# Hybrid attention block on eight cores: new instruction orders, and slice 0 of x and its weights in two transfers

**Profiler page.** How to read it: one execution, slowest core, us unless ns; L and a number is a source line. 1 busy time by engine, 2 the same in 40 slices (tenths; PEclk the granted TensorE clock), 3 DMA queues, 4 the chain that set the end, 5 groups by cost and what they waited for, 6 DMA issues and landing times.

```text
span 218.4 us, 3574 instructions; the slowest of 8 cores (214.5 to 218.4 us)
## 1 busy us (share of the span) xinstructions
PE 194.1 (89%) x1126; PEld 128.0 (59%) x1126; DVE 87.8 (40%) x165; ACT 69.5 (32%) x152; POOL 43.6 (20%) x61
## 2 busy tenths in 40 slices
PE   7269999989999999999999589999999999776773
PEld 7147876846767777665754353454546696423451
DVE  0178994377636567622325462154320001214101
ACT  2394640377130437531227622230410016000100
POOL 5142766566004001300004630100000000100000
PEclk9757999999999999999999999999999999969997
DMA  5999999516969962992499952999959990999911
GB/s 112 260 326 323 363 332 338 206 42 210 303 227 251 296 254 96 309 303 90 183 299 291 341 213 63 314 270 323 330 197 284 294 362 30 294 287 312 350 75 48
DMA packets 8401, 53.49 MB, mean 245 GB/s; under 512 B 1088, under 2 KB 1472, under 8 KB 2368
## 3 DMA queue, kind: packets, MB, share of 16 engines
q1 hardware_dynamic: 7808, 52.47, 75.1%
q10 hardware_dynamic: 576, 0.81, 1.3%
HBM read 53.01 MB, written 0.26 MB: 244 GB/s over the span
## 4 chain that ended last, share of the span: by engine, by line
PE 75%; DMA 12%; DVE 5%; issue 4%; ACT 2%; DVEq 0%; SPq 0%; ACTq 0%
PE PS L1094 10%; PE PS L1098 9%; PE PS L1100 9%; PE PS L1099 9%; PE PS L1048 8%; DMA ring<-wst 8%; PE PS L1246 7%; PE PS L1106 4%; PE PS L1062 4%; DMA xw_sb<-xw 4%; PE PS L1088 2%; PE PS L1228 2%; PE PS L1053 2%; PE PS L1260 2%; PE PS L1057 2%
## 5 line engine op out<-in xcount | busy, mean ns | idle before, releaser
L1098 PE MATMUL PS<-kv_hi,hT_hi 128*128 128x512 f32 x64 | 27.3, 427 | 6.4 <-DVE hT_lo L771 6.4
L1099 PE MATMUL PS<-kv_lo,hT_hi 128*128 128x512 f32 x64 | 26.3, 411 | 0.0
L1100 PE MATMUL PS<-kv_hi,hT_lo 128*128 128x512 f32 x64 | 26.2, 410 | 0.0
L486 POOL TENSOR_SCALAR st<-st 128x4 f32<-128x4 f32 (+3 forms) x12 | 4.4, 366 | 105.4 <-DVE st L937 49.6
L1094 PE MATMUL PS<-ring,ho 128*64 128x512 f32 x96 | 23.0, 602 | 0.0
L1048 PE MATMUL PS<-ring,ho 128*64 128x256 f32 x160 | 19.0, 384 | 0.0
L1098 PEld LDWEIGHTS PS<-kv_hi,hT_hi 128*128 128x128 f32 x64 | 12.7, 198 | 9.7 <-issue 7.0
L918 DVE TENSOR_REDUCE st<-PS 128x1 f32<-128x512 f32 x12 | 8.3, 692 | 21.8 <-PE PS L1196 13.2
L689 ACT ACTIVATE Pr<-PS,st 128x512 f32<-128x512 f32 x12 | 8.2, 686 | 26.9 <-DVE st L918 25.1
L487 POOL TENSOR_TENSOR st<-st,half_pow 128x4 f32<-128x4 f32 (+3 forms) x12 | 15.4, 1285 | 1.8
L1048 PEld LDWEIGHTS PS<-ring,ho 128*64 128x64 f32 x160 | 10.8, 136 | 7.0 <-issue 2.4
(11 more groups left out here) (228 smaller groups left out, 300.6 us busy)
## 6 DMA issues: line engine op xcount, KB each, us to landing
ring<-wst SPq DMA_DIRECT2D x45, 1024.0 KB, 12.0
xw_sb<-xw SPq DMA_DIRECT2D x4, 512.0 KB, 9.5
ring<-xw SPq DMA_DIRECT2D x2, 1024.0 KB, 14.7
misc_sb<-misc SPq DMA_DIRECT2D x1, 800.0 KB, 17.3
late_sb<-late ACTq DMA_DIRECT2D x1, 384.0 KB, 7.4
xr_sb<-xr ACTq DMA_DIRECT2D x1, 256.0 KB, 2.7
out<-acc SPq DMA_DIRECT2D x4, 64.0 KB, 2.0
w_sb<-w ACTq DMA_DIRECT2D x1, 128.0 KB, 8.9
```

What stands on the lines that cost most here:

```text
L1098: pe.matmul(o, s[0], m[0], start=start, stop=False)
L1099: pe.matmul(o, s[0], m[1], start=False, stop=False)
L1100: return pe.matmul(o, s[1], m[0], start=False, stop=stop)
```

**Starting point.**

- time, median of 3 runs: 219.94 us
- profiled execution, its own time: 220.63 us
- its span on the slowest core: 218.4 us
- spans of the 8 cores: 214.5 to 218.4 us
- TensorE busy: 194.1 us (89%)
- VectorE, ScalarE, GpSimd busy: 87.8, 69.5, 43.6 us
- moved by DMA: 53.49 MB, mean 245 GB/s

**Task.**

```python
h = rms_norm(x, norm_g)
aq, ak, av, ag, bq, bkv, bbg, bg, cu, cg, mg = split(h @ w_in)
oa = rms_norm(diff_attention(rms(aq), rms(ak), av, lam), a_subln_g) * (1 - lam_init)
ya = (oa * silu(ag)) @ w_branch[0]
ob = nsa_attention(...)          # compressed, selected and window keys, 3 gates from bbg
yb = (ob * silu(bg)) @ w_branch[1]
oc = pool_mixer(cu, c_w, c_scale)   # trailing means over 2, 4, 8, 16 positions
yc = (oc * silu(cg)) @ w_branch[2]
g = sigmoid(mg)                     # three gates per channel
out = x + (g[0] * ya + g[1] * yb + g[2] * yc) @ w_out
```

**Patch.** The item order of STREAM and the step lists of all four engines are new. Slice 0 of x and of the sw weights comes as two transfers, each with a semaphore of its own, in place of one; the steps "x 0" and "ssq 0" wait only for that of x, "split sw 0" for that of the weights. In "kv sw 0" the four high by high products are issued first, waiting only for the high halves, and then the other eight, waiting for the low halves. The diff, with the middle of the lists cut:

```diff
-STREAM = """ag.0 bq.0 bq.1 aq.0 cmp.0 bg.0 ag.1 aq.1 ak.0 bg.1 cg.0 cg.1 ph.0 ak.1 mg0.0 mg0.1 mg0.2 mg0.3 ph.1 mg1.0 mg1.1 mg1.2 ph.2 mg1.3
-    ph.3 cu.0 mg2.0 cu.1 mg2.1 mg2.2 mg2.3 xt.0 xt.1 wb2.0 wb2.1 av.0 av.1 wb0.0 wb1.0 wb1.1 wb0.1 wo.0 wo.1 wo.2 wo.3""".split()
+STREAM = """bq.0 bq.1 ag.0 cmp.0 aq.0 ag.1 bg.0 aq.1 ak.0 cg.0 bg.1 ph.0 ak.1 cg.1 mg0.0 mg0.1 ph.1 mg0.2 ph.2 mg0.3 mg1.0 ph.3 mg1.1 cu.0
+    mg1.2 mg1.3 mg2.0 cu.1 mg2.1 mg2.2 mg2.3 xt.0 xt.1 wb2.0 av.0 wb2.1 av.1 wb1.0 wb1.1 wb0.0 wb0.1 wo.0 wo.1 wo.2 wo.3""".split()
 PE_ORDER = """
-    kv sw 0, kv sw 1, kv sw 2, kv sw 3, kv sw 4, bbg, kv sw 5, own bq.0, osum, own bq.1, sums, kv sw 6, kv sw 7, rrow, own ag.0,
+    kv sw 0, kv sw 1, kv sw 2, kv sw 3, kv sw 4, bbg, own bq.0, kv sw 5, osum, own bq.1, sums, kv sw 6, kv sw 7, rrow, own ag.0,
...
-    mg2.1, own mg2.2, px 0, own mg2.3, px 1, px 2, cw, gtr cg, px 3, own wb2.0, pva, own wb2.1, otr, own wb1.0, own wb1.1,
-    own wb0.0, mtr 0, own wb0.1, mtr 1, own wo.0, own wo.1, own wo.2, own wo.3
+    pt 3, own mg2.2, gtr cg, px 0, px 1, px 2, own mg2.3, px 3, cw, own wb2.0, pva, own wb2.1, own wb1.0, own wb1.1, otr, own wb0.0,
+    mtr 0, own wo.0, own wb0.1, mtr 1, own wo.1, own wo.2, own wo.3
 ACT_ORDER = """
-    split sw 0, ssq 0, ssq 1, x 0, split sw 1, split sw 2, x 1, x 2, ssq 2, split sw 3, x 3, ssq 3, x 4, ssq 4, split sw 4, split sw 5,
+    x 0, split sw 0, split sw 1, x 1, ssq 0, ssq 1, x 2, split sw 2, ssq 2, x 3, ssq 3, x 4, split sw 3, ssq 4, split sw 4, x 5, ssq 5,
...
 DVE_ORDER = """
-    split sw 0, x 0, x 1, split sw 1, x 2, split sw 2, x 3, x 4, split sw 3, split sw 4, split sw 5, x 5, x 6, consts, split sw 6,
+    x 0, split sw 0, x 1, split sw 1, split sw 2, x 2, x 3, split sw 3, x 4, split sw 4, consts, x 5, split sw 5, x 6, x 7, split sw 6,
...
-            for i in range(len(PARTS)):
+            sp.dma_start(xw[:, 0, 0:SEQ], xw_in[:, 0:SEQ]).then_inc(x0_loaded, 16)
+            sp.dma_start(xw[:, 0, SEQ:2 * SEQ], xw_in[:, SEQ:2 * SEQ]).then_inc(xw_loaded[0], 16)
+            for i in range(1, len(PARTS)):
                 xw_part(i)
...
-                    act.wait_ge(xw_loaded[part(a)], 16)
+                    act.wait_ge(xw_loaded[part(a)] if a else x0_loaded, 16)
...
+                    if (a, k) == ("sw", 0):
+                        pe.wait_ge(hi_done, u + 1)
+                        pe.wait_ge(hT_hi_done, k + 1)
+                        s = [[h[:, k, t * P:(t + 1) * P] for h in (hT_hi, hT_lo)] for t in range(NT)]
+                        for t in range(NT):
+                            pe.matmul(PS[:, t, :], s[t][0], m[0], start=True, stop=False)
+                        pe.wait_ge(lo_done, u + 1)
+                        pe.wait_ge(hT_lo_done, k + 1)
+                        for t in range(NT):
+                            pe.matmul(PS[:, t, :], s[t][0], m[1], start=False, stop=False)
+                            ins = pe.matmul(PS[:, t, :], s[t][1], m[0], start=False, stop=False)
+                        ins.then_inc(used_kv, 1)
+                        continue
```

More of the change, by code:

```diff
@@ L21 @@
 ITEM = 2048
 PE_ORDER = """
-    kv sw 0, kv sw 1, kv sw 2, kv sw 3, kv sw 4, bbg, kv sw 5, own bq.0, osum, own bq.1, sums, kv sw 6, kv sw 7, rrow, own ag.0,
-    qtr bq, own ag.1, ktr sw 0, cmp 0, ktr sw 1, cmp 1, ktr sw 2, own aq.0, own bg.0, ktr sw 3, own aq.1, cmp 2, cmp 3, sc 4, own cg.0,
-    own bg.1, qtr aq, kv ak 0, sc 5, pt 4, kv ak 1, sc 6, own cg.1, kv ak 2, pt 5, kv ak 3, gtr bg, sc 7, pt 6, kv ak 4, pt 7, sc 8,
-    pv 0, own mg0.0, own ph.0, own mg0.1, sc 9, kv ak 5, pt 8, kv ak 6, own mg0.2, sc 10, kv ak 7, pt 9, own mg0.3, sc 11, pt 10,
@@ L29 @@
-    own ph.1, pt 11, ktr ak 0, own ph.2, ktr ak 1, own ph.3, ktr ak 2, pv 1, ktr ak 3, own mg1.0, htr, own mg1.1, phi2, sc 0,
-    own mg1.2, sc 1, kctr, own mg1.3, csc, pt 0, own cu.0, pt 1, sc 2, cpt, own cu.1, pv 2, sc 3, pt 2, pool, own mg2.0, pt 3,
-    own mg2.1, own mg2.2, px 0, own mg2.3, px 1, px 2, cw, gtr cg, px 3, own wb2.0, pva, own wb2.1, otr, own wb1.0, own wb1.1,
-    own wb0.0, mtr 0, own wb0.1, mtr 1, own wo.0, own wo.1, own wo.2, own wo.3
+    kv sw 0, kv sw 1, kv sw 2, kv sw 3, kv sw 4, bbg, own bq.0, kv sw 5, osum, own bq.1, sums, kv sw 6, kv sw 7, rrow, own ag.0,
@@ new lines @@
+    qtr bq, own ag.1, ktr sw 0, own aq.0, cmp 0, ktr sw 1, cmp 1, ktr sw 2, own aq.1, ktr sw 3, cmp 2, own bg.0, sc 4, cmp 3, qtr aq,
+    own cg.0, kv ak 0, sc 5, kv ak 1, sc 6, pt 4, kv ak 2, own bg.1, sc 7, pt 5, kv ak 3, gtr bg, own cg.1, pt 6, kv ak 4, pt 7, sc 8,
+    pv 0, own mg0.0, own ph.0, sc 9, kv ak 5, sc 10, pt 8, kv ak 6, sc 11, pt 9, kv ak 7, own mg0.1, own mg0.2, pt 10, own mg0.3,
+    pt 11, own ph.1, ktr ak 0, own ph.2, ktr ak 1, own ph.3, ktr ak 2, pv 1, ktr ak 3, own mg1.0, htr, own mg1.1, phi2, sc 0,
@@ L33 @@
+    own mg1.2, sc 1, own mg1.3, kctr, csc, pt 0, own cu.0, pt 1, sc 2, cpt, own cu.1, sc 3, pt 2, pv 2, pool, own mg2.0, own mg2.1,
+    pt 3, own mg2.2, gtr cg, px 0, px 1, px 2, own mg2.3, px 3, cw, own wb2.0, pva, own wb2.1, own wb1.0, own wb1.1, otr, own wb0.0,
+    mtr 0, own wo.0, own wb0.1, mtr 1, own wo.1, own wo.2, own wo.3
 """
 ACT_ORDER = """
-    split sw 0, ssq 0, ssq 1, x 0, split sw 1, split sw 2, x 1, x 2, ssq 2, split sw 3, x 3, ssq 3, x 4, ssq 4, split sw 4, split sw 5,
-    x 5, ssq 5, ssq 6, x 6, split sw 6, split sw 7, x 7, sso, ssq 7, consts, qs bq, drain bbg, split cmp 0, kd sw 0, kd sw 1, kd sw 2,
@@ L37 @@
[L37 to L40, removed]
@@ L41 @@
-    kctr, ex 1, csc, drain mg1, ex 2, cpt, drain cu, ex 3, drain pool, gtr cg, pxd 0, pxd 1, drain mg2, pxd 2, pxd 3, oas, otd, mtr 0,
-    mtr 1
+    x 0, split sw 0, split sw 1, x 1, ssq 0, ssq 1, x 2, split sw 2, ssq 2, x 3, ssq 3, x 4, split sw 3, ssq 4, split sw 4, x 5, ssq 5,
+    x 6, x 7, ssq 6, split sw 5, sso, ssq 7, split sw 6, split sw 7, consts, drain bbg, qs bq, split cmp 0, kd sw 0, kd sw 1, kd sw 2,
+    rrow, kd sw 3, qtd bq, split cmp 1, split cmp 2, ktd sw 0, split cmp 3, ktd sw 1, ktd sw 2, split ak 0, drain ag, qs aq,
@@ new lines @@
+    split ak 1, ktd sw 3, split ak 2, qtd aq, ex 4, ex 5, cmpd 0, split ak 3, split ak 4, cmpd 1, split ak 5, ex 6, split ak 6, ptd 4,
+    drain bg, ptd 5, ex 7, gtr bg, ptd 6, drain cg, split ak 7, ptd 7, ex 8, ex 9, ptd 8, ex 10, ptd 9, kd ak 0, kd ak 1, kd ak 2,
+    kd ak 3, ex 11, ptd 10, ptd 11, drain mg0, xr, ktd ak 0, ktd ak 1, drain ph, ktd ak 2, ktd ak 3, htr, phi2, ex 0, ex 1, kctr, late,
+    csc, cpt, drain mg1, ex 2, drain cu, drain pool, ex 3, pxd 0, gtr cg, drain mg2, pxd 1, pxd 2, pxd 3, oas, otd, mtr 0, mtr 1
@@ L43 @@
 """
 DVE_ORDER = """
-    split sw 0, x 0, x 1, split sw 1, x 2, split sw 2, x 3, x 4, split sw 3, split sw 4, split sw 5, x 5, x 6, consts, split sw 6,
-    osum, x 7, split sw 7, sums, qs bq, ks sw 0, rdiag, split cmp 0, qn bq, ks sw 1, gates, kn sw 0, ks sw 2, ks sw 3, qtd bq,
-    split cmp 1, kn sw 1, ktd sw 0, kn sw 3, split cmp 2, kn sw 2, ktd sw 1, split cmp 3, split ak 0, ktd sw 2, qs aq, ktd sw 3,
-    split ak 1, qn aq, cmpd 0, cmpd 1, mx 4, ps 4, qtd aq, mx 5, gate ag, split ak 2, ps 5, mx 6, split ak 3, split ak 4, xb 0, ps 6,
@@ L49 @@
-    gate bg, split ak 5, mx 7, ps 7, drain pv0, mx 8, split ak 6, mx 9, gate cg, ps 8, split ak 7, mx 10, ps 9, ps 10, ks ak 0, mx 11,
-    ks ak 1, ps 11, ks ak 2, kn ak 0, ktd ak 0, kn ak 1, kn ak 2, ks ak 3, ktd ak 1, kn ak 3, ktd ak 2, drain ph, ktd ak 3, mx 0, phi2,
-    mx 1, drain pv1, kctr, ps 0, csc, cps, ps 1, ptd 0, ptd 1, mx 2, ps 2, drain pv2, mx 3, ps 3, ptd 2, ptd 3, drain cw, oas, merge 2,
+    x 0, split sw 0, x 1, split sw 1, split sw 2, x 2, x 3, split sw 3, x 4, split sw 4, consts, x 5, split sw 5, x 6, x 7, split sw 6,
@@ new lines @@
+    osum, split sw 7, qs bq, sums, rdiag, split cmp 0, ks sw 0, ks sw 1, qn bq, ks sw 2, kn sw 0, ks sw 3, qtd bq, split cmp 1,
+    kn sw 1, split cmp 2, kn sw 2, ktd sw 0, split cmp 3, kn sw 3, ktd sw 1, ktd sw 2, split ak 0, ktd sw 3, gates, qs aq, qn aq,
+    split ak 1, cmpd 0, mx 4, qtd aq, cmpd 1, gate ag, mx 5, ps 4, ps 5, split ak 2, split ak 3, mx 6, ps 6, split ak 4, gate bg, mx 7,
+    xb 0, ps 7, mx 8, split ak 5, split ak 6, drain pv0, split ak 7, mx 9, ps 8, mx 10, ps 9, ks ak 0, gate cg, ps 10, ks ak 1, mx 11,
@@ L52 @@
+    ks ak 2, ps 11, kn ak 1, kn ak 0, ks ak 3, ktd ak 0, kn ak 2, ktd ak 1, kn ak 3, drain ph, ktd ak 2, ktd ak 3, mx 0, phi2,
+    drain pv1, mx 1, kctr, ps 0, ptd 0, ps 1, csc, cps, ptd 1, mx 2, ps 2, drain pv2, mx 3, ptd 2, ps 3, ptd 3, drain cw, merge 2, oas,
     oan, merge 1, merge0 0, merge0 1, final 0, final 1
@@ L54 @@
 POOL_ORDER = """
-    ssum 0, ssum 1, ssum 2, ssum 3, ownh, ssum 4, ssum 5, sso, ssum 6, ssum 7, osum, sums, qs bq, ks sw 0, ks sw 1, ks sw 2, ks sw 3,
-    qs aq, xb 1, xpad, ks ak 0, ks ak 1, ptc, ks ak 2, ks ak 3, phi2, oas
+    ssum 0, ssum 1, ssum 2, ssum 3, ownh, ssum 4, ssum 5, sso, ssum 6, ssum 7, osum, sums, qs bq, ks sw 0, ks sw 1, ks sw 2, xpad,
```

(6 more changed lines are left out.)

**After the run.** The kernel now needs 1.2% more time.

| | before | after |
|---|---|---|
| time, median | 219.91 us | 222.4 us |
| ratio, 95% interval | | 1.0124 [1.0097, 1.015] |
| profiled execution, its own time | 220.63 us | 222.18 us |
| its span, slowest core | 218.4 us | 220.6 us |
| spans of the 8 cores | 214.5 to 218.4 us | 215.6 to 220.6 us |

The kernel became slower by 1.2%, where 2.2% faster was forecast. Every kernel here has some slower executions, in which cores of one die or of both run longer at a lower granted clock; the ratios leave them out, the times in us are medians over all.

A forecast was written before the change was run, and what follows sets the result against it. TensorE, busy 194.1 of 218.4 us, was taken as the bound. Start 2.8, end 2.5 and middle 0 sum to 5.3 us; 4.9 was taken off 219.9, giving 215.0 us, range 212.0 to 218.6.

The forecast's parts named there:

- an earlier start: At slice 0: TensorE's first product starts near 10.2 us instead of 13.04, moving the start by 2.8 us.
- a better end: Last products: wb1 fills a 2.69 us transpose wait, the 1.10 us load wait goes, new waits come; net about 2.5 us.
- the reshuffled middle: Between start and end: orders differ nearly everywhere, but TensorE idles under 5 us; counted 0, uncertain by 2.5 us either way.
- the carrying of the start's gain to the end: After the low clock: TensorE has no idle time until 44 us, so the start's 2.8 us carry.
- the rival's 3 us of waits: Middle: added waits for VectorE, ScalarE and ring slots give back the start, ending at 218; chance of within 2%: 0.42.
- the clock neither adds nor takes: At the start: the same low-clock stretch is expected, only earlier, so the clock changes nothing.
- the vanished waits for loads: At the end: wb0 weights move behind wb1, the last load's slot frees earlier, so its 1.10 us wait should go.

**Why the prediction was wrong.**

The prediction took 4.9 us off 219.9: 2.8 for an earlier start, 2.5 for a better end, and 0 with an uncertainty of 2.5 for the reshuffled middle. The change measured 222.4 us, 1.2% slower (1.0124).

**The main cause.** The new list of VectorE has its constants step ahead of the low halves of slice 5; before it stood behind them. The step waits for the misc transfer (800 KB, the constants' input), which lands at 22.4 us, and works until 32.25 us. VectorE goes through its list in order, so on the slowest core TensorE idled 4.76 us before slice 5 and then ran ten products at half clock, 2.1 us more. Over the eight cores (medians) slices 5 to 7 were done 23.3 us after slices 0 to 4, before 15.7 us: 7.6 us more, of which the earlier start made good 3.9. With this step alone moved in the old kernel, it took 227.9 us instead of 219.7 (ratio 1.0335). With it alone moved back in the changed kernel, side by side on one chip, the time fell from 220.5 to 217.2 us, which is 1.9% below the kernel before on that chip. It fell by less than 6.9 us, as VectorE is then late for the next step behind the constants: TensorE waits up to 2.6 us at the sums of squares. The Trainium skill ("PSUM — Partial Sum Buffer", section "Engine vs sequencer instructions") calls VectorE's queue strict FIFO; by that rule the trace agrees, with the low half of slice 5 starting at 32.61 us, 0.36 us after the constants.

**The failed step.** It is the carrying of the start's gain to the end: "TensorE has no idle time from there to 44 us, so the 2.8 us carry", where "there" is the end of the low clock at 19 us. That holds for the old lists and was taken over for the new ones. In them TensorE waited 4.7 to 7.1 us for slice 5. The lists were read at the head and the tail, and the move of "consts" stood in the diff, in the first line of VectorE's list. The rows to price it were there too: in the kernel before, the misc transfer lands at 22.7 us and the step takes VectorE from 26.32 to 32.9 us. The middle's bounds of 2.5 us, and the rival's 3 us of waits, were too narrow for it: from slices 0 to 4 done to all slices done the slowest core took 21.5 us instead of 15.7.

**The start.** The direction was right, the size and the reason were not. Slices 0 to 4 were done 3.9 us sooner (medians 28.95 and 25.05 us). The sum took the start for 10.2 us, at half clock; it came at 6.4 to 8.7, at the full clock, and then TensorE waited 1.6 to 3.7 us for slice 1. The step "the clock neither adds nor takes" missed too: every core of the kernel before had 6.8 to 10.3 us at half clock in its first 19 us, and five of eight cores of the changed kernel none before 30 us. The split of the transfer and the early products had little part in the gain: with them undone and the new orders kept, TensorE's first product came 1.7 us later (medians 9.4 and 7.7 us), but slices 0 to 4 were done at 25.45 us. What held TensorE before was ScalarE's list, in which the high half of slice 0 of x stood behind the squares of slice 1, whose data land at about 10 us; the new list has it first. No run moves that step alone, so its share is read from the rows. With the start alone in the old orders, that step moved to the front with it, the kernel was 0.6% faster (0.9942). In the new orders with the constants back, the split and the early products added nothing (217.2 us with them, 216.8 without): there VectorE, which TensorE waits for behind its constants, sets when the last slices can go.

**The end.** 2.5 us were forecast. At full clock the stretch from the start of the end stage (the product with av) to the start of the last product took 26.7 us after the change, on each of the three cores that were at it. Before, the two such cores took 27.6 and 30.1 us, and in two variants of the old orders such cores took 26.8 to 29.3. So the order of the loads brought 0.8 to 3.4 us in this pair of traces, and the vanished waits for loads make up nearly all of it (0.82 us on the one core, 1.25 and 1.89 on the other). That they would go was forecast rightly. The new order of the steps gave nothing: with the old one put back that stretch took 26.5 us. wb1 can't follow wb2.1 at once; it waited 1.29 us for VectorE to merge wb2, and that merge now stands ahead of the sum of squares that the transpose needs. The sum had no term for it.

**The clock.** Four of eight cores had 0.81 of the full clock from about 188 us on, with 3.4 us at half clock inside; there the same stretch took 31.6 us instead of 26.7. A core with such a half-clock stretch alone took 28.4, so the 0.81 level cost 3.2 us of the 4.9. The kernel before had 0.81 on four cores too, but only from 209 to 211 us on. The clock decides the slowest core: the changed kernel was 1.2% slower than before on one chip and level with it on another (0.9965 [0.9905, 1.0025]). Why these cores in these executions isn't settled. It isn't the start, as four cores fell to 0.81 at 188 us with the start undone as well. The runs here can't say whether the denser middle or the order of the end helps to bring it on.

**The middle.** From all slices done to the end stage the new orders took 136.6 us instead of 138.95, so the reshuffled middle gained 2.4 us, within the 2.5 us of uncertainty. The prediction put TensorE's idle time there under 5 us; from 45 to 184 us it was 5.6 us before and 3.5 us after. On the slowest core the sum is: slices 0 to 4 done 3.0 us earlier, then 5.8 us lost until all slices are done, 2.1 gained to the end stage, 1.5 lost to the last product; 2.2 us in all, the difference of the two spans (218.4 and 220.6).

**What to carry to other kernels.**

When a diff rewrites in-order lists, go through it step by step for the first transfer or long step that has moved ahead of something the bound engine needs, and price it by that step's length in the old trace; idle time in the old trace says nothing of the new lists. An earlier start is worth only what the next input leaves of it. On eight cores the slowest core's clock can hide or undo a few microseconds, so compare one step's start over all cores, and kernels side by side on one chip, before a time is explained.

**What the hardware showed.**

- The granted clock has a value beside its two levels: 0.81. In the changed kernel it held cores 2, 3, 6 and 7 from about 188 us, in the kernel before cores 0, 1, 6 and 7 from 209 to 211 us. The Trainium skill ("TensorE: Matmul & The Clock Gate", section "Seeing it yourself") tells of a peak-current limit at 13/16 of the clock that takes a whole die once three of its cores run dense matmuls. The level agrees; the extent doesn't: cores 0 and 1 of the same die, and 4 and 5 of the other, were not at it. With the start undone it was cores 4 to 7, a whole die, and none of the other.
- The constants took 9.6 to 9.7 us after the change and 6.6 to 8.8 before, over the cores. After it (core 2) the 128x128 cast took 1.24 us, from 22.59 us, beside a GpSimd multiply of 1.26 us from 22.50. Of two equal 64x64 copies the first took 1.30 us, from 23.76 us, beside a GpSimd addition from 23.71 to 25.01, and the second 0.19. Before it (core 7) both copies ran while GpSimd stood still from 27.55 to 29.22 us, and took 0.18 and 0.19 us. The Trainium skill ("SBUF — State Buffer", section "Who interferes with whom") says that VectorE's copies and casts can take a pair of ports that it shares with GpSimd, and that whichever comes first holds the pair for its whole instruction; by that rule the traces agree.
